# Waiting product by product at the start of a down half, and two table products placed around the gate norm's sum

## The diff under test

In a down half, the first output block waits for each gated product ahead of the product that reads it, where it waited once for the last of them. In the tiles that are not widened, a wait for the PSUM bank's last reader is added ahead of the half. Of the eight table products, that of block 1 is issued ahead of the gate norm's sum, and that of block 0 behind it; the other six stay in the gate loop. In the widened tile the order in which PSUM slots are given out follows, and VectorE waits for both table products before it uses the first.

```diff
-        wide_order += [("D2", k, 0) for k in range(KT_D)] + [("N", 3, 0)]
-        for k in range(KT_D):
+        wide_order += [("D2", k, 0) for k in range(KT_D)] + [("N", 3, 0), ("L", 0, 0), ("L", 1, 0)]
+        wide_order += [("G", 0, 0), ("G", 1, 0)]
+        for k in range(2, KT_D):
             wide_order += [("G", k, 0), ("L", k, 0)]
...
             def down(t, half):
                 first, last = (0, HALF_FT) if half == 0 else (HALF_FT, FT)
+                if not t.wide:
+                    pe.wait_ge(up_in, 2 * (FT * t.g + (HALF_FT if half == 0 else FT - 1)))
                 for k in range(KT_D):
-                    if k == 0:
-                        pe.wait_ge(up_act, FT * t.g + last)
...
                     for f in range(first, last):
+                        if k == 0:
+                            pe.wait_ge(up_act, FT * t.g + f + 1)
                         ins = product(t, t.d_bank(half, k), RING[:, s, (f - first) * P:(f - first + 1) * P], t.af(f),
                                       f == first, f == last - 1)
...
                 if half == 1:
+                    pe.wait_ge(wple_full, 16 * (t.g + 1))
+                    pe.wait_ge(ple_in, 16 * (t.g + 1))
+                    layer_input(t, 1)
                     if t.wide:
                         slot_free(t, ("N", 3, 0), std_b, 3 * t.g + 2)
                     residual_sum(t, 3)
+                    if not t.wide:
+                        pe.wait_ge(h_add, 24 * (t.g + 1))
+                    layer_input(t, 0)
                     index_units(("norm", t.g, 0, 0))
+            def layer_input(t, k):
+                slot_free(t, ("L", k, 0), gate_done, 8 * t.g + k + 1)
+                for i in range(2):
+                    ins = product(t, t.l_bank(k), t.wple()[:, i, k * P:(k + 1) * P], t.ple(i), i == 0, i == 1)
+                ins.then_inc(ple_full, 1)
...
             def gate(t):
-                pe.wait_ge(wple_full, 16 * (t.g + 1))
-                pe.wait_ge(ple_in, 16 * (t.g + 1))
...
-                    slot_free(t, ("L", k, 0), gate_done, 8 * t.g + k + 1)
-                    for i in range(2):
-                        ins = product(t, t.l_bank(k), t.wple()[:, i, k * P:(k + 1) * P], t.ple(i), i == 0, i == 1)
-                    ins.then_inc(ple_full, 1)
+                    if k >= 2:
+                        layer_input(t, k)
...
-                    ve.wait_ge(ple_full, 8 * t.g + k + 1)
+                    ve.wait_ge(ple_full, 8 * t.g + max(k + 1, 2))
```

## What the kernel has to compute

```python
hn = rmsnorm(h, g_ffn)
u, ffn_state = causal_dwconv(hn @ w_up, ffn_prev, w_fc, b_fc)     # 1024 -> 2 x 2816
h = h + (silu(u[..., :D_FF]) * u[..., D_FF:]) @ w_down            # 2816 -> 1024
gate = sigmoid(rmsnorm(h, g_ple) @ w_ple_gate)                    # 1024 -> 1024
h = h + (p @ w_ple) * gate                                        # p has 256 columns
y = rmsnorm(h, g_final)
```

## Where the time went without the edit

| | |
|---|---|
| median of 3 runs | 4252.46 us (4251.48 to 4258.03) |
| span of the profiled execution | 4247.4 us |
| TensorE matmul busy | 3950.2 us, 93% |
| VectorE busy | 2656.8 us, 63% |
| ScalarE busy | 1086.0 us, 26% |
| GpSimd busy | 802.8 us, 19% |
| chain that ended last | TensorE 78%, VectorE 14%, ScalarE 4%, issue 2%, DMA 1% |

### One profiled run, no edit

How to read it: one execution, slowest core, us unless ns; L and a number is a source line. 1 busy time by engine, 2 the same in 40 slices (tenths; PEclk the granted TensorE clock), 3 DMA queues, 4 the chain that set the end, 5 groups by cost and what they waited for, 6 DMA issues and landing times.

```text
span 4247.4 us, 40412 instructions
## 1 busy us (share of the span) xinstructions
PE 3950.2 (93%) x13224; PEld 2023.6 (48%) x13224; DVE 2656.8 (63%) x4869; ACT 1086.0 (26%) x2166; POOL 802.8 (19%) x1089
## 2 busy tenths in 40 slices
PE   8978889999989999999989999999989889999997
PEld 3633344444444444444444444334334447777775
DVE  6785877889654368887785449999688421321213
ACT  1124102212144122122155122222125541220211
POOL 5440005555000000000000019996000000000000
PEclk9979999999999999999999999999999999999998
DMA  4352114445221111122110212121210093112121
GB/s 145 122 138 80 60 60 145 146 146 162 75 91 46 64 70 60 65 79 71 64 56 35 79 52 77 54 70 65 69 66 12 1 272 107 68 60 74 67 80 44
DMA packets 157636, 349.76 MB, mean 82 GB/s; under 512 B 21488, under 2 KB 103920, under 8 KB 135824
## 3 DMA queue, kind: packets, MB, share of 16 engines
q1 hardware_dynamic: 124112, 274.74, 19.3%
q0 software_dynamic: 33344, 72.68, 5.8%
HBM read 334.33 MB, written 55.16 MB: 92 GB/s over the span
## 4 chain that ended last, share of the span: by engine, by line
PE 78%; DVE 14%; ACT 4%; issue 2%; DMA 1%; SPq 0%; POOL 0%; DVEq 0%; ACTq 0%; POOLq 0%
PE ps L1041 34%; PE ps L1039 16%; PE ps L1054 12%; DVE t_t L2173 5%; PE ps L1218 3%; PE ps L1258 3%; PE ps L1269 3%; PE ps L1102 2%; DVE arena L2441 1%; DVE arena L2128 1%; PE ps L1405 1%; PE ps L1078 1%; DVE threshold_tried L2177 1%; ACT arena L1646 1%; PE ps L1062 1%
## 5 line engine op out<-in xcount | busy, mean ns | idle before, releaser
L1041 PE MATMUL ps<-arena,weight_ring 128*128 128x512 f32 x3936 | 1725.3, 599 | 34.9 <-DVE arena L2457 16.6
L1041 PEld LDWEIGHTS ps<-arena,weight_ring 128*128 128x128 f32 x3936 | 751.8, 192 | 997.8 <-issue 968.7
L2173 DVE TENSOR_SCALAR_CACHE_REDUCE t_t<-arena,threshold_tried 128x384 bf16<-128x384 f32 (+13 forms) x448 | 661.8, 1477 | 10.9
L1039 PE MATMUL ps<-arena,weight_ring 128*128 128x288 f32 x2592 | 637.2, 409 | 16.4 <-DVE arena L1985 11.1
L1039 PEld LDWEIGHTS ps<-arena,weight_ring 128*128 128x128 f32 x2592 | 495.5, 191 | 155.5 <-issue 12.7
L1054 PE MATMUL ps<-arena,weight_ring 128*128 128x512 f32 (+1 forms) x1360 | 520.3, 545 | 3.9 <-DVE arena L2063 3.5
L2441 DVE SCALAR_TENSOR_TENSOR arena<-arena,ffn_conv_w 128x512 f32<-128x512 f32 x352 | 281.9, 801 | 338.5 <-ACT ffn_carry L1906 244.7
L1054 PEld LDWEIGHTS ps<-arena,weight_ring 128*128 128x128 f32 x1360 | 251.8, 205 | 264.9 <-issue 259.7
L1890 ACT COPY arena<-ffn_carry 128x2 f32<-128x2 f32 x176 | 33.9, 192 | 1176.5 <-PE ps L1041 816.2
L2412 DVE TENSOR_TENSOR arena<-arena,ps 128x512 f32<-128x512 f32 (+1 forms) x96 | 67.3, 701 | 329.4 <-PE ps L1039 197.4
L981 POOL DMA_DIRECT2D out_y<-arena x3 | 2.7, 895 | 1321.1 <-DVE arena L1985 1152.4
(11 more groups left out here) (229 smaller groups left out, 3653.4 us busy)
## 6 DMA issues: line engine op xcount, KB each, us to landing
weight_ring<-in_w_pairs SPq DMA_DIRECT2D x165, 1024.0 KB, 4.8
weight_ring<-in_w_down SPq DMA_DIRECT2D x64, 704.0 KB, 4.1
gathered_k<-in_k_t POOLq DMA_DIRECT2D x256, 64.0 KB, 2.1
gathered_v<-in_v_t POOLq DMA_DIRECT2D x256, 64.0 KB, 2.1
arena<-gathered_k SPq DMA_DIRECT2D x64, 256.0 KB, 5.5
arena<-gathered_v SPq DMA_DIRECT2D x64, 256.0 KB, 3.3
arena<-in_x_t SPq DMA_DIRECT2D x8, 1024.0 KB, 9.7
gathered_idx<-in_idx_t POOLq DMA_DIRECT2D x256, 32.0 KB, 2.0
```

Of the source, the lines that this page charges most:

```text
L1039: ins = mm(bank[:, half, :], w, src[:, half, :], start=start, stop=stop)
L1041: ins = mm(bank, w, src, start=start, stop=stop)
L2173: step(W.tensor_scalar(junk, S, TRY[:, :].bitcast(F32), 0.0, ALU.is_ge, ALU.add, accum_out=COUNT[:, :]))
```

## Expected

TensorE was taken to bound the kernel where the change acts. Waits of 21.3 us and 11 us from table products made 32 us, or 4220 us; about a fifth taken off gave 4226 us, between 4214 and 4244.

## Timing with the edit

New time over old: 0.9903, so faster.

The changed kernel took 4211.14 us in the median of four runs (4209.4 to 4215.26), beside 4251.97 us before (four runs). The ratio is 0.9903, with an interval of 0.9889 to 0.9917: 41 us faster, 35 to 47 us by the interval. That is outside the predicted range, on the fast side. The profiled execution's span went from 4247.4 to 4213.7 us.

What follows compares the result with a forecast made beforehand.

Steps and rivals of the forecast that it cites:

- both mechanisms: Down halves lose their waits for the last gated product, 21.3 us; two table products leave each tile's gate loop, 11 us.
- All 21.3 us should go: Second down halves: TensorE's waits for the last gated product, 16.6 us in three tiles and 4.7 us in the widened, vanish.
- I take off about a fifth: Between the tiles: VectorE's selection work is also on the chain, so about a fifth of the gain may turn into waiting.
- The first halves were to gain nothing: First down halves: the last gated product they read is one up group old, so no wait shows.
- Ten products were to run inside the longest wait: Second half's first group: ten of eleven products, 8.8 us, fit inside the longest wait of 8.4 us.
- The separate waits were to be nearly free: Down halves: waiting product by product costs almost nothing, as the gate's first group already does so, 9.28 us for eight.
- the predicted 0.5 to 1.2 us: Gate norm's sum: the table product ahead fits only partly, so the sum and all behind it come this much later.
- The table products were to bring 11 us net: Gate loop: two table products leave it, 3.5 us a tile; after the later sum about 2.7 us a tile remain.
- The feared way to a slower kernel: VectorE gives back three tiles' gains, 88 separate waits each uncover 0.15 us of weight load: 4258 us; slower, chance 0.03.

## Afterwards

### Why the prediction was wrong: the waits cost more than their length, and little was taken back

The prediction was 4226 us, 26 us faster; the kernel took 4211 us, 41 us faster. The direction and both mechanisms held. Two steps missed, both the same way.

**The main cause: second halves that no longer wait.** With separate waits in the second down halves alone, and nothing else changed, the kernel took 4223.2 us against 4253.0, 30 us faster. With the two table products alone it took 4240.5 us, 12.5 us faster. Together that is about the whole gain of 41 us.

**First step that failed: "All 21.3 us should go".** This term was the printed length of TensorE's waits for the last gated product. The second halves in fact shortened by 5.8, 7.0, 9.8 and 6.7 us in the four tiles, 29.3 us. The missing part was paid after the waits: behind pauses of 3.85 to 8.39 us TensorE ran at 1.2 GHz, the lower of its two clock levels, and not at 2.4 GHz. In the first tile the granted clock was 0.50 from 1 to 4 us behind the wait, and matmuls of 512 columns came every 0.85 us there and not every 0.43 us. Over the first six microseconds of those halves the granted clock was 0.59 to 0.72. A kernel that kept each wait but filled it with products that nobody reads had a granted clock of 1.00 there, and its second halves were 7.5 us shorter, though the real products began no earlier. So about 21.8 us of the 29.3 are the wait and 7.5 the clock. The filled kernel's time, 0.9992 of before with an interval of 0.9983 to 1.0001, does not show the 7.5 us; the traces of the halves do. The prediction had the trace for this too: it took the pace of products behind a wait from the eight that open the gate, 9.28 us, and put what was beyond the usual pace down to the drain. The weight loads in that stretch were 0.85 us apart, the same slow start.

The Trainium skill, on the page "TensorE: Matmul & The Clock Gate", section "HAM oscillation — how this bites in real kernels", tells of a kernel that waits for transfers between its bursts of products and pays the low clock at the start of every burst. The trace agrees, with VectorE in the place of the transfers: 0.59 to 0.72 granted behind the waits, 1.00 where they were filled.

**Second step that failed: "I take off about a fifth".** The 6 us were taken off because VectorE's selection work lies on the chain between the tiles, where part of the gain was to turn into waiting. No such loss is seen. With separate waits in the second halves alone, the halves got 29.3 us shorter and the kernel 30 us faster, 23 to 36 us by the interval. Behind the halves, from the gate norm's reciprocal to the final norm's, the first three tiles got 10.4 us shorter in the full change, where two table products of four matmuls, 0.43 us each, are 3.4 us a tile, 10.3 us in three. It did not come evenly: in the first tile 0.8 us of it went where the gate's first products ran slowly for somewhat longer than before. That VectorE is on the chain was no reason for a deduction, since it stood waiting for TensorE too: 6.19 us ahead of its first addition in the third tile's second half, and no time there after the change. That reason is read from the trace; no run tested it by itself.

**Steps that held.** The first halves were to gain nothing, and they took the same time before and after, to 0.01 us in every tile. Ten products were to run inside the longest wait, and they did: the last product's weight load in the third tile's first group comes after 0.65 us of idle time, where 0.24 us is usual, and TensorE stood over 8 us there before. The separate waits were to be nearly free: in the first two tiles the second half took 75.54 us for 88 products, 0.86 us each, the pace of an up group. The table product ahead of the norm's sum delayed it by 0.77 us in three tiles and 1.08 us in the widened one, inside the predicted 0.5 to 1.2 us. The table products were to bring 11 us net; 14.3 us behind the reciprocal less 3.4 us ahead of it are 10.9 us. The feared way to a slower kernel, with the first three tiles' gains given back and 0.15 us lost at each separate wait, did not open.

**The sum again.** 29.3 us from the second halves, less 3.4 us for the later sums, plus 14.3 us up to the final norms are 40.2 us in the trace, in the parts that changed; the runs gained 40.8 us, with 35 to 47 in the interval. The predicted 21.3 and 11 us with the 7.5 us of the clock, and with no fifth taken off, would have been 40 us. The two missed steps, 7.5 and 6 us, are most of the 15 us between prediction and measurement.

### What to carry to other kernels

A wait on TensorE can cost more than its printed length: look at the spacing of the weight loads just behind it and at the granted clock there, and add what the slow start costs. Where a group of products sums over inputs that come one after another, wait for each input ahead of its own product: all but the last can then run inside the wait, as far as it is long enough. Take nothing off for another engine's share of the chain before seeing whether that engine waits for the one that you speed up.

### What the runs showed of the hardware

A pause of TensorE of 3.85 us was followed by matmuls at half pace, 0.85 us apart for some 3 us, which cost about 1.7 us. In that tile the granted clock was still 1.00 in the pause itself and 0.50 from 1 to 4 us behind it. With the pause filled but for 0.42 us, the clock over the 6 us around its end was 1.00. The gate's start is still slow after the change: behind pauses of 3.33, 2.27 and 3.62 us in the last three tiles the granted clock over its first 9 us is 0.81. That these pauses cause it was not tested by a run. The 88 separate waits, each ahead of its own product, left no mark on the pace of 0.43 us for a matmul.
